# Half squares, a pooling gate on VectorE, fewer routing operations and reversals ahead of maxima in a two-layer DiT kernel

### What is the reference?

```python
def rms_norm(x, g):
    return x * lax.rsqrt(jnp.mean(x * x, axis=-1, keepdims=True) + EPS) * g

def pool_mixer(u, w_pool, pool_scale):                 # layer 1; 4 windows: 2, 4, 8, 16
    ...
        outs.append(jnp.einsum('bld,de->ble', mean - u[:, :, ch], w_pool[g]))
    return jnp.concatenate(outs, axis=-1) * pool_scale

def grouped_moe(u, w_router, b_router, w_gate, w_up, w_down):
    s = jax.nn.sigmoid(u @ w_router)
    sb = s + b_router
    grp = sb.reshape(sb.shape[:-1] + (4, 4))
    group_score = jnp.sum(lax.top_k(grp, 2)[0], axis=-1)
    sel_group = jnp.argmax(group_score, axis=-1)
    _, idx = lax.top_k(jnp.where(in_group, sb, -jnp.inf), 2)
    ...
    for e in range(16):
        y = y + gates[..., e:e + 1] * ((silu(u @ w_gate[e]) * (u @ w_up[e])) @ w_down[e])

def reference(...):
    for layer in range(2):
        u = modulate(rms_norm(h, norm1_g[layer]), sh1, sc1)
        y = even_mixer(...) if layer % 2 == 0 else pool_mixer(u, w_pool[0], pool_scale[0])
        h = h + g1 * y
        h = h + g2 * grouped_moe(modulate(rms_norm(h, norm2_g[layer]), sh2, sc2), ...)
    return rms_norm(h, final_g)
```

### What does the change do?

- Every square of a norm over 1024 columns becomes two of 512, each started by its own addition to h, with 1/1024 in its scale; the two sums are added with EPS in one operation. In the branch without overflow the squares stand inside the branch.
- The power of both tiles is one GpSimd operation, but for the norm ahead of the second expert layer, where each tile goes by itself as far as the normalised rows.
- The pooling weights are gated on VectorE, in two operations behind the pooling norm, instead of one on GpSimd.
- Routing: one reduction over all six sums of two in a group instead of three kinds; equality and weight in one operation for each tile; no subtraction of 1 from the ranks (the places are compared from 1 on); the overflow flag is taken later.
- `keep_clock(6, 4)` becomes `keep_clock(6, 3)`.
- Attention: the maxima of turns i+1 and i+2 follow the reversal of every odd turn i, in place of the maximum of i+2 behind each reversal.

```diff
-            keep_clock(6, 4)
+            keep_clock(6, 3)
...
-            pe.wait_ge(pool_T, 1)
+            pe.wait_ge(pool_T, 3)
             pe.wait_ge(pool_Ta, 1)
-            pe.wait_ge(pool_chain, POOL_GATED)
...
-            def stats(norm, *ready):
-                for tt in range(NT):
-                    act.wait_ge(*ready[tt])
-                    A(sq_out, h[:, tt], ACT.Square, accum_out=ss[:, tt:tt + 1]).then_inc(n_sq, 1)
-                    act.wait_ge(n_sq, NT * norm + tt + 1)
+            def squares(norm, parts, ready):
+                for n, (tt, nh) in enumerate(parts):
+                    act.wait_ge(*ready[n])
+                    if n:
+                        act.wait_ge(n_sq, 4 * norm + n)
+                    cols = slice(nh * F, (nh + 1) * F)
+                    A((yg if norm in NORM_MOE else sq_out)[:, cols], h[:, tt, cols], ACT.Square, scale=D ** -0.5,
+                      accum_out=ss[:, 2 * nh + tt:2 * nh + tt + 1]).then_inc(n_sq, 1)
...
                 with act.Else():
                     count_skipped(act, "act")
+                    last = 4 * ((l + 1) * PAIRS - 1)
+                    squares(norm, BY_COLUMNS, [(MAIN["sc_add"], last + n + 1) for n in range(4)])
...
                 softmax_back(i)
                 if i == 0:
                     readout_mean(1)
-                if i + 2 < BH * NT:
-                    softmax_max(i + 2)
+                if i % 2:
+                    for later in (i + 1, i + 2):
+                        if later < BH * NT:
+                            softmax_max(later)
...
-            def mean_square(norm, tiles=range(NT)):
-                for tt in tiles:
-                    dve.wait_ge(n_sq, NT * norm + tt + 1)
-                    V.tensor_scalar(ms[:, tt:tt + 1], ss[:, tt:tt + 1], 1.0 / D, EPS, ALU.mult, ALU.add).then_inc(n_ms, 1)
+            def mean_square(norm, tiles, squared):
+                dve.wait_ge(n_sq, 4 * norm + squared)
+                V.scalar_tensor_tensor(ms[:, tiles], ss[:, tiles], EPS, ss[:, tiles.start + 2:tiles.stop + 2], ALU.add,
+                                       ALU.add).then_inc(n_ms, tiles.stop - tiles.start)
...
-                link(V.tensor_tensor(v2(tmp, n), v2(src, n), bc1(red, n), ALU.is_equal))
-                link(V.tensor_tensor(v2(tmp, n), v2(tmp, n), weights.unsqueeze(1).to_broadcast([P, NT, n]), ALU.mult))
+                for tt in range(NT):
+                    last = V.scalar_tensor_tensor(tmp[:, tt * n:(tt + 1) * n], src[:, tt * n:(tt + 1) * n],
+                                                  red[:, tt:tt + 1], weights, ALU.is_equal, ALU.mult)
+                link(last)
...
-                V.tensor_reduce(v2(gsc, NG), v3(d1, NG, 3), axis=AX.X, op=ALU.max)
-                link(V.tensor_reduce(v2(w4, NG), v3(d2, NG, 2), axis=AX.X, op=ALU.max))
-                link(V.tensor_tensor(gsc, gsc, w4, ALU.max))
-                link(V.tensor_tensor(gsc, gsc, d3, ALU.max))
+                link(V.tensor_reduce(v2(gsc, NG), sums, axis=AX.X, op=ALU.max))
...
-                link(V.tensor_scalar(rk, rk, -1.0, None, ALU.add))
-                V.tensor_scalar(flag[0:1, l:l + 1], cnt[0:1, 0:1], CAP + 0.5, None, ALU.is_gt).then_inc(s["routed"], 1)
-                dve.wait_ge(s["routed"], l + 1)
...
+            dve.wait_ge(s_wpool, 32)
+            dve.wait_ge(s_row, 16 * EARLY_ROWS + 16)
+            w_pooling = m_slot(M_POOL)[:, 0:8 * T].rearrange("p (g c n) -> p g c n", g=4, c=2)
+            for g in (0, 2):
+                V.tensor_tensor(w_pooling[:, g:g + 2], w_pooling[:, g:g + 2],
+                                MB[:, 0, g * T:(g + 2) * T].rearrange("p (g n) -> p g n", g=2).unsqueeze(2).to_broadcast(
+                                    [P, 2, 2, T]), ALU.mult).then_inc(pool_T, 1)
...
-            def norm_power(norm):
-                for tt in range(NT):
-                    power(n_ms, NT * norm + tt + 1, rstd[:, tt:tt + 1], ms[:, tt:tt + 1], n_rstd)
+            def norm_power(norm, tiles):
+                n = tiles.stop - tiles.start
+                pool.wait_ge(n_ms, NT * norm + tiles.stop)
+                Gp.tensor_tensor(rstd[:, tiles], ms[:, tiles], half.to_broadcast([P, n]), ALU.pow).then_inc(n_rstd, n)
...
-            Gp.tensor_tensor(w_pooling, w_pooling,
-                             MB[:, 0].rearrange("p (g n) -> p g n", g=4).unsqueeze(2).to_broadcast([P, 4, 2, T]),
-                             ALU.mult).then_inc(pool_chain, 1)
```

More of the change, by code:

```diff
@@ L316, in build @@
         pT = area(0, [8, T], M)
-        sq_out = yg
+        sq_out = area(4, [2 * F], M)
         fin = area(8, [NT, D], M)
@@ L368, in build @@
         n_sq, n_ms, n_rstd, fin_out = sem("n_sq"), sem("n_ms"), sem("n_rstd"), sem("fin_out")
-        MODROW_ZERO, GAIN_ONES, ATD_ZERO, GATE_ONES, POOL_GATED = 1, 2, 3, 4, 5
+        MODROW_ZERO, GAIN_ONES, ATD_ZERO, GATE_ONES = 1, 2, 3, 4
         NORM_MOE, NORM_POOL, NORM_LAST = (0, 2), 1, 3
+        BY_COLUMNS, BY_ROWS = ((0, 0), (1, 0), (0, 1), (1, 1)), ((0, 0), (0, 1), (1, 0), (1, 1))
         STEPS = ("p_ready", "xg_ps", "xT_act", "xT_dve", "g_done", "silu", "PT_ps", "PT", "u_done", "hid",
@@ L1298, in experts, with moe @@
                 return go
-            def moe(l):
+            def moe(l, norm):
                 load_table(ACT.Sigmoid)
@@ L1316, in moe @@
                             outputs_high(OVER, n)
+                    squares(norm, BY_COLUMNS, [(L["h_ready"], NT * (l + 1))] * 4)
                 with act.Else():
                     count_skipped(act, "act")
+                    last = 4 * ((l + 1) * PAIRS - 1)
+                    squares(norm, BY_COLUMNS, [(MAIN["sc_add"], last + n + 1) for n in range(4)])
             act.wait_ge(y_done, 2 * NT)
-            stats(NORM_MOE[0], (h1_ready, 3), (h1_ready, 4))
-            moe(0)
-            stats(NORM_POOL, (L["h_ready"], 1), (L["h_ready"], 2))
+            squares(NORM_MOE[0], BY_COLUMNS, [(h1_ready, n + 1) for n in range(4)])
+            moe(0, NORM_POOL)
             act.wait_ge(pool_ps, 2)
@@ L1327, in _ @@
             last.then_inc(pool_Ta, 1)
-            stats(NORM_MOE[1], (pool_h, 2), (pool_h, 4))
-            moe(1)
-            stats(NORM_LAST, (L["h_ready"], 3), (L["h_ready"], 4))
+            squares(NORM_MOE[1], BY_ROWS, [(pool_h, n + 1) for n in range(4)])
+            moe(1, NORM_LAST)
         @block.vector
@@ L1631, in norm_mod, with norm_only @@
                 dve.wait_ge(done, before + 8)
-            def norm_only(norm, done, before):
-                for tt in range(NT):
[L1637 to L1641, removed]
+            def norm_only(norm, tt, done):
+                dve.wait_ge(n_rstd, NT * norm + tt + 1)
+                V.tensor_scalar(u2[:, tt].rearrange("p (k m) -> p k m", k=KC),
+                                h[:, tt].rearrange("p (m k) -> p k m", k=KC), rstd[:, tt:tt + 1], None,
+                                ALU.mult).then_inc(done, 1)
             def modulated(dst, src, l, k):
@@ L1646, in _ @@
             G, s_, sbi = rs[:, 0:8], rs[:, 16:48], rs[:, 48:80]
-            d1, d2, d3 = rs[:, 80:104], rs[:, 104:120], rs[:, 120:128]
+            two = rs[:, 80:128]
             gsc, gm, w4 = rs[:, 128:136], rs[:, 136:138], rs[:, 138:146]
@@ L1682, in route @@
                 a = v3(sbi, NG, NE)
-                V.tensor_tensor(v3(d1, NG, 3), a[:, :, :, 0:3], a[:, :, :, 1:4], ALU.add)
-                V.tensor_tensor(v3(d2, NG, 2), a[:, :, :, 0:2], a[:, :, :, 2:4], ALU.add)
-                link(V.tensor_tensor(v3(d3, NG, 1), a[:, :, :, 0:1], a[:, :, :, 3:4], ALU.add))
-                V.tensor_reduce(v2(gsc, NG), v3(d1, NG, 3), axis=AX.X, op=ALU.max)
-                link(V.tensor_reduce(v2(w4, NG), v3(d2, NG, 2), axis=AX.X, op=ALU.max))
-                link(V.tensor_tensor(gsc, gsc, w4, ALU.max))
-                link(V.tensor_tensor(gsc, gsc, d3, ALU.max))
+                sums = v3(two, NG, 6)
+                V.tensor_tensor(sums[:, :, :, 0:3], a[:, :, :, 0:3], a[:, :, :, 1:4], ALU.add)
+                V.tensor_tensor(sums[:, :, :, 3:5], a[:, :, :, 0:2], a[:, :, :, 2:4], ALU.add)
+                link(V.tensor_tensor(sums[:, :, :, 5:6], a[:, :, :, 0:1], a[:, :, :, 3:4], ALU.add))
+                link(V.tensor_reduce(v2(gsc, NG), sums, axis=AX.X, op=ALU.max))
                 first_max(G, gsc, NG, cst[:, C_W4:C_W4 + 4], w4)
                 in_g = v2(G, NG).unsqueeze(3).to_broadcast([P, NT, NG, NE])
-                link(V.tensor_scalar(w4, G, -NEG, NEG, ALU.mult, ALU.add))
+                V.tensor_scalar(w4, G, -NEG, NEG, ALU.mult, ALU.add)
                 link(V.tensor_tensor(v3(m16, NG, NE), v3(sbi, NG, NE), in_g, ALU.mult))
@@ L1710, in route @@
                 link(V.scalar_tensor_tensor(rk, psum[4][:, 0:32], 1.0, o1, ALU.add, ALU.mult))
-                link(V.tensor_scalar(rk, rk, -1.0, None, ALU.add))
-                V.tensor_scalar(flag[0:1, l:l + 1], cnt[0:1, 0:1], CAP + 0.5, None, ALU.is_gt).then_inc(s["routed"], 1)
```

(56 more changed lines are left out.)

### What does the profiler show before the change?

How to read it: one execution, slowest core, us unless ns; L and a number is a source line. 1 busy time by engine, 2 the same in 40 slices (tenths; PEclk the granted TensorE clock), 3 DMA queues, 4 the chain that set the end, 5 groups by cost and what they waited for, 6 DMA issues and landing times.

```text
span 857.3 us, 9566 instructions
## 1 busy us (share of the span) xinstructions
PE 772.8 (90%) x3919; PEld 403.4 (47%) x3919; DVE 338.9 (40%) x623; ACT 198.7 (23%) x368; POOL 73.2 (9%) x101
## 2 busy tenths in 40 slices
PE   1699999999998899899999999876999999999983
PEld 0376676557655676524335342324643535334331
DVE  2353347558603655603233241226622314223213
ACT  3134224323203553301111021111411102111101
POOL 3100000000072540100000000002100000000000
PEclk9899999999998999999999999997999999999998
DMA  9977757707658949999999999999839999999991
GB/s 353 412 283 295 285 209 287 293 2 295 269 81 281 64 149 422 419 421 422 419 421 420 421 422 421 421 409 419 351 131 424 421 420 420 422 420 421 422 412 57
DMA packets 50047, 285.92 MB, mean 334 GB/s; under 512 B 5136, under 2 KB 6216, under 8 KB 19280
## 3 DMA queue, kind: packets, MB, share of 16 engines
q1 hardware_dynamic: 46720, 277.89, 79.5%
q0 software_dynamic: 3056, 6.81, 5.3%
q10 hardware_dynamic: 224, 0.57, 0.2%
HBM read 284.16 MB, written 1.07 MB: 333 GB/s over the span
## 4 chain that ended last, share of the span: by engine, by line
PE 65%; DMA 14%; DVE 10%; SPq 6%; ACT 2%; issue 1%; POOL 1%; ACTq 0%; POOLq 0%; DVEq 0%
PE bank L911 20%; PE bank L939 11%; DMA sb_ring<-in_w_up 7%; SPq L504 6%; DMA sb_ring<-in_w_mod 4%; PE bank L583 3%; PE bank L669 3%; PE bank L666 3%; PE bank L641 3%; PE bank L642 3%; PE bank L643 3%; DMA sb_mixer_arena<-in_rpb 3%; PE bank L892 2%; PE bank L893 2%; PE bank L954 2%; PE bank L955 1%
## 5 line engine op out<-in xcount | busy, mean ns | idle before, releaser
L911 PE MATMUL bank<-sb_ring,sb_gathered 128*64 128x512 f32 x512 | 142.3, 595 | 6.7 <-DMA sb_ring<-in_w_up 6.3
L911 PE MATMUL bank<-sb_ring_b,sb_gathered 128*64 128x512 f32 x512 | 142.1, 595 | 4.8 <-DMA sb_ring_b<-in_w_gate 2.4
L911 PEld LDWEIGHTS bank<-sb_ring,sb_gathered 128*64 128x64 f32 x512 | 43.8, 137 | 77.9 <-issue 66.9
L911 PEld LDWEIGHTS bank<-sb_ring_b,sb_gathered 128*64 128x64 f32 x512 | 44.0, 137 | 74.4 <-issue 73.3
L939 PE MATMUL bank<-sb_ring,sb_moe_arena 128*64 128x512 f32 x256 | 72.5, 610 | 4.1 <-ACT sb_moe_arena L1278 4.1
L939 PE MATMUL bank<-sb_ring_b,sb_moe_arena 128*64 128x512 f32 x256 | 70.8, 595 | 2.7 <-ACT sb_moe_arena L1278 2.7
L1757 DVE TENSOR_TENSOR sb_moe_arena<-sb_moe_arena,bank 128x512 f32<-128x512 f32 x16 | 17.3, 1078 | 125.7 <-PE bank L911 125.7
L1771 DVE SCALAR_TENSOR_TENSOR sb_moe_arena<-bank,sb_moe_arena 128x512 f32<-128x512 f32 x32 | 22.6, 746 | 109.4 <-PE bank L939 109.4
L583 PE MATMUL bank<-sb_ring,sb_small 128*32 128x512 f32 x384 | 49.1, 636 | 14.5 <-DMA sb_ring<-in_w_mod 14.5
L669 PE MATMUL bank<-sb_mixer_arena,sb_ring 128*128 128x256 f32 (+1 forms) x192 | 57.1, 451 | 0.0
L1274 ACT ACTIVATE sb_moe_split<-sb_moe_arena 128x512 fp32r<-128x512 f32 x32 | 20.2, 631 | 128.3 <-DVE sb_moe_arena L1771 127.9
(11 more groups left out here) (250 smaller groups left out, 1085.3 us busy)
## 6 DMA issues: line engine op xcount, KB each, us to landing
sb_ring<-in_w_mod SPq DMA_DIRECT2D x24, 2048.0 KB, 12.5
sb_ring_b<-in_w_gate SPq DMA_DIRECT2D x32, 1024.0 KB, 17.0
sb_ring_b<-in_w_up SPq DMA_DIRECT2D x32, 1024.0 KB, 20.3
sb_ring<-in_w_down SPq DMA_DIRECT2D x32, 1024.0 KB, 24.8
sb_ring<-in_w_gate SPq DMA_DIRECT2D x32, 1024.0 KB, 21.6
sb_ring_b<-in_w_down SPq DMA_DIRECT2D x32, 1024.0 KB, 22.9
sb_ring<-in_w_up SPq DMA_DIRECT2D x32, 1024.0 KB, 22.9
sb_ring<-in_w_in SPq DMA_DIRECT2D x8, 2048.0 KB, 17.5
```

The source lines that it names most:

```text
L911: last = mm(bank[64 * e:64 * e + 64, :], xT[:, k, at:at + 64], w[e][:, k * F:(k + 1) * F], start=k == 0, stop=k == KC - 1, tile_position=( ...
```

### How fast was the old version?

| | |
|---|---|
| median of 3 runs | 860.48 us (855.81 to 861.09) |
| the profiled execution | 859.07 us, span 857.3 us |
| TensorE busy | 772.8 us, 90% |
| VectorE busy | 338.9 us, 40% |
| ScalarE busy | 198.7 us, 23% |
| GpSimd busy | 73.2 us, 9% |
| DMA | 285.92 MB, mean 334 GB/s |

### What was expected?

Three places were taken to set the time: the attention, the stretch between the expert layers and the end. Their gains, 4 + 7.3 + 1.4 = 12.7 us, gave 847.8; with a little kept back, 849 us, range 845 to 855.

### Did it help?

The kernel needs nearly the same time, 0.47% less.

| | before | after |
|---|---|---|
| median, 20 runs each | 860.26 us (855.81 to 862.85) | 856.81 us (852.01 to 861.02) |
| ratio, 95% interval | | 0.9953 (0.9939 to 0.9967) |
| profiled execution, span | 859.07, 857.3 us | 857.13, 855.1 us |
| VectorE, GpSimd busy | 338.9, 73.2 us | 334.4, 64.1 us |

The kernel is 0.5% faster, about 4 us (the quotient of the two medians is 0.996, within the interval). The prediction was 849 us (845 to 855).

The account below looks back on a forecast made before the run.

Parts of the forecast that it names:

- the attention gets 4 us shorter: Attention: with both reversals first, TensorE's own work limits, some 4.4 us per pair against 5.3; 4 us taken.
- so this passes on: Behind the attention: the first expert layer's transfers start behind it and run without a pause, so its 4 us count.
- Between the layers: Between the expert layers: 4.2, 2.2 and 0.9 us, together 7.3 us, which count because the weight stream has a hole there.
- the collision of the gate with the subtractions: Between the layers: GpSimd's gate multiplication slows VectorE's two low-half subtractions to 5.62 us from about 1.4; moving it gains 4.2 us.
- the squares: Between the layers: half squares begun as each addition ends cut the mean square's 3.10 us wait to about 0.9; 2.2 us.
- routing: Between the layers: some five small routing operations of about 0.17 us each give 0.9 us.
- The tail: End of the kernel: the second power (1.54 us) and the second full square go, for 1.4 us.
- The rival named for slower: Attention: both maxima fall behind the odd reversal, adding 1.1 us in seven pairs; 863 us, chance of slower 0.04.

### Why the prediction missed

The direction was right, the size was not: 849 us was forecast, 856.81 measured against 860.26 before (ratio 0.9953, interval 0.9939 to 0.9967).

**The main cause: the quicker attention's gain did not pass on.** The prediction said that the attention gets 4 us shorter, that the weight transfers start behind it and run without a pause, and that the gain therefore reaches the end. The first part held: from the attention's first score to the first expert weights' issue 47.7 us in place of 52.1, of which the other parts of the change may have given some (50.6 us with the old order and all else changed). The step that failed is "so this passes on": layer 0's last up weights landed 297.9 us after the first score in place of 295.8, 2.1 us later where 4 us were to be won. Two things took the gain.

First, four modulation rows (2 MB) come from GpSimd's queue behind its chain of bias loads, about 44 us after the first score whatever the attention's order. Before, the first of them was issued 4.9 us ahead of SyncE's next load (a block of modulation weights) and 7.6 us ahead of the first expert weights; now it is 1.0 and 3.7 us. What is left passes inside a stream that is already full: by time and rate 1.3 MB more, 3.1 us. Leaving three of the rows out shortened the time from the stream's start to those up weights by 4.6 us with the new order and by 1.4 us with the old one, a difference of 3.1 us again. The Trainium skill states the mechanism on its page "DMA: Bandwidth & Descriptors", section "Issuing engines are not separate DMA queues": transfers of different issuing engines run on the same 16 DMA engines and interleave. The traces agree: from the stream's start to those up weights the engines moved 420 GB/s with the rows inside (the row wait moved) and 421 with three of them left out.

Second, the rows land late inside that stream (the last takes 12.9 us; before, the four took 4.0 to 6.4 us), and VectorE waits for them ahead of the last four weight splits, which do not need them. It waits 9.5 us; TensorE stands 6.5 us of that, has a mean granted clock of 0.77 from 320 to 335 us, and the next weight slots open late. That is 3.3 us at layer 0's last up weights: so much earlier they landed with the row wait moved behind the splits.

The runs show both. With the attention put back as it was and the rest of the change kept, the kernel took 853.04 us; with the new order alone in the kernel before, 863.18 us, slower than before by 0.13 to 0.52%. So the attention's part cost the change 3 to 4 us where it was to bring 4. With the row wait moved behind the splits the changed kernel took 852.87 us, but that is no less than with the old attention. Only with three of the four rows left out (constants in their place) did the new order bring anything: 849.46 us against 852.58 with the old one, and 1.9 us of that seen at the up weights.

**Between the layers** 7.3 us were forecast and 5.0 came (from layer 0's last up weights to layer 1's first gate matmul 63.5 us in place of 68.5). By parts, from both traces: to the last addition 4.3 us gained (forecast 4.2, the collision of the gate with the subtractions); to the band matmuls 1.6 (forecast 2.2 for the squares, whose four halves follow each other 0.82 us apart while the additions come 0.62 us apart); the band matmuls lost 1.7; the rest gained 0.8 (forecast 0.9 for routing). The lost term is one that the prediction left out, TensorE's clock. The filler matmuls before ran at a mean granted clock of 0.59, so that four of them (eight records) took 5.96 us and left 0.92 us idle; now three (six records) at full clock take 2.84 us and leave 2.46 us, and the band matmuls run at 0.79. That the change dropped one filler may have added to this; no run put it back.

**The collision was real but not lasting.** The prediction read 5.62 us for two subtractions and credited the gate's move with 4.2 us. In the profiled execution of the kernel before one of the two took 4.96 us, beside the gate multiplication of 4.93 us on GpSimd; the median of all 32 is 0.69. The Trainium skill, page "SBUF — State Buffer", section "SBUF: two separate sides", calls the port pair that VectorE and GpSimd share an exclusive lock, which also a VectorE operation with two SBUF inputs takes against a GpSimd operation that reads SBUF. The traces agree: the subtraction has two SBUF inputs and took the 4.96 us, while the additions to h, which read PSUM and one SBUF input, took 0.69 us each beside the gate and 0.68 without it. But with the gate put back on GpSimd in the changed kernel it began 0.3 us after the subtractions, which took 1.35 us for the pair, and the time was 855.76 us, not measurably different from the whole change. The gate's start hangs on the landing of the bands (the pooling's constant matrices), the subtractions on TensorE: counted from the landing of layer 0's last up weights, the gate began at 15.6 us in the kernel before and at 17.1 us with the gate put back, the subtractions at 15.5 us in both. So the forecast of 4.2 us met its number without its reason being shown: the collision was gone with the gate on GpSimd too. The move removes a hazard; no run shows that it made this kernel faster. Whether the other executions of the kernel before had the collision, no trace tells.

**The tail** was forecast at 1.4 us and brought 1.8 (27.9 us in place of 29.7 from the last up weights to the end).

The sum in place of 4 + 7.3 + 1.4: minus 2.1, plus 5.0, plus 0.1 in the stream of layer 1, plus 1.8, or 4.8 us, less 2.7 us by which the profiled execution of the changed kernel was late at the first score already, ahead of all that was changed; that leaves 2.1 us, the spans differ by 2.2 us and the medians by 3.5. The rival named for slower, maxima held up behind the odd reversal, did not occur: the attention got shorter.

### What carries over to other kernels?

Before a gain on the engines is passed on through a stream of transfers, list what else must move in the same stretch: bytes that used to pass ahead of the stream's start enter it when it starts earlier, and the gain is gone at the stream's rate. A wait ahead of a loop belongs in front of the first operation that needs the data, not in front of the loop, because slack that hides it can vanish with an unrelated speed-up. A collision seen in one execution is credited in full only if its two sides are tied to the same event.

### What did the runs show of the hardware that was not expected?

A 512 KB row load took 3.8 us to land where it was the only one and ran ahead of the stream (three rows left out). The four of them took 4.0 to 6.4 us in the kernel before, 4.4 to 12.9 us in the changed kernel and 4.9 to 16.1 us with the attention's order alone, the later ones with the stream of weights beside them.

A fixed number of filler matmuls covers little more than half the time once the clock is up, and the clock fell afterwards: three took 2.84 us at the full clock and 5.13 us at a mean granted clock of 0.55 (in the kernel with three rows left out). Three in 2.84 us left 2.46 us idle and a band stage of 7.23 us; three in 5.13 us left nearly no idling, and four in 5.96 us (0.59) left 0.92 us, each with a band stage of 5.54 us. With the attention alone in the kernel before, four fillers took 3.70 us at the full clock, 3.19 us of idling followed, and the band stage took 8.38 us; that kernel, in whose trace the collision was missing too, lost there nearly all that it had won by this (68.0 us between the layers against 68.5). Why the scatter matmuls just ahead ran at the low clock in some kernels (0.63 us each) and not in others (0.39), with the same 2.33 us of idling before them, stays open.
